# Reordering the loads of cached keys and values among the attention weights of a hybrid decoder step

### What is the reference?

```python
mk_p, mv_p = memory_kv(mem_prompt, norm_mem_g, w_xk, w_xv)     # 256 memory rows, 1024x1024 weights
y = concat([o_a, o_b]) @ w_out                                  # token mixer's output
x = x + y

def cross_attention(h, mem_k, mem_v, w_xq, w_xo):
    q = (h @ w_xq).reshape(Bn, L, X_HEADS, X_HD)                # 4 heads of 256
    s = einsum("blhd,bmhd->bhlm", q, mem_k) * (X_HD ** -0.5)
    pr = softmax(s, axis=-1)
    o = einsum("bhlm,bmhd->blhd", pr, mem_v).reshape(Bn, L, D)
    return o @ w_xo

x = x + cross_attention(rms_norm(x, norm_x_g), mem_k, mem_v, w_xq, w_xo)
x = x + moe_ffn(rms_norm(x, norm_ffn_g), w_router, b_router, w1, b1, w2, b2)   # 32 experts, top 4
```

### What was edited?

The order of the loads and the slots of the last 20 of the 48 units. One key unit is issued behind each of w_out units 2 and 3 and w_xq units 0, 1 and 2, instead of five in one piece. The remaining keys, the values and w_xo follow in an order and in slots written out in a list, each ahead of a wait for the unit that had its slot. Cached value units 0 to 2 take slots 10, 6 and 7, those of the upper parts, after w_xq units 1, 2 and 3 are used. ScalarE's casts of w_xo units 0 to 2, which write these slots again, get a wait for value units 0 to 2. The first expert pairs are issued in another order, with other waits.

```diff
--- before.py
+++ after.py
@@ -53,7 +53,7 @@
 U_IN, U_XK, U_XV, U_OUT, U_XQ, U_KC, U_VC, U_XO = 0, 12, 16, 20, 24, 28, 36, 44
 PRE_UNITS = 48
 SPLIT_UNITS = [u + i for u in (U_XV, U_OUT, U_XQ, U_XO) for i in range(4)]
-EARLY = 5
+LATE_SLOT = [SLOTS - 5 + k for k in range(5)] + [4, 5, 0] + [10, 6, 7] + [1, 2, 3] + [11, 12] + [13, 14, 4, 5]
 
 
 IN_BASE = [512, 1024, 2560, 0, 1536, 2048]
@@ -315,15 +315,7 @@
 
         def unit_slot(u):
 
-            if u < U_KC:
-                return u % PRE
-            if u < U_KC + EARLY:
-                return SLOTS - EARLY + u - U_KC
-            if u < U_XO - EARLY:
-                return (u - EARLY) % PRE
-            if u < U_XO:
-                return SLOTS - EARLY + u - (U_XO - EARLY)
-            return (U_KC + u - U_XO) % PRE
+            return u % PRE if u < U_KC else LATE_SLOT[u - U_KC]
 
         def unit_fill(u):
             return sum(unit_slot(w) == unit_slot(u) for w in range(u + 1))
@@ -369,17 +361,14 @@
                     sp.wait_ge(gm_done, TT)
                     sp.wait_ge(sp_out, 16)
                     sp.wait_ge(gv_out, 16)
-                    for k in range(EARLY):
-                        load_unit(U_KC + k)
-            for n in range(PRE):
-                wait_unit_used(sp, U_KC - PRE + n)
-                load_unit(U_KC + EARLY + n)
-            for n in range(EARLY):
-                wait_unit_used(sp, U_KC + n)
-                load_unit(U_XO - EARLY + n)
-            for n in range(4):
-                wait_unit_used(sp, U_KC + EARLY + n)
-                load_unit(U_XO + n)
+                if U_XV + PRE <= u < U_XV + PRE + 5:
+                    load_unit(U_KC + u - U_XV - PRE)
+            for u, before in ((U_KC + 5, U_OUT + 2), (U_KC + 6, U_OUT + 3), (U_KC + 7, U_XQ), (U_VC + 3, U_XQ + 1),
+                              (U_VC, U_XQ + 1), (U_VC + 4, U_XQ + 2), (U_VC + 1, U_XQ + 2), (U_VC + 5, U_XQ + 3),
+                              (U_VC + 2, U_XQ + 3), (U_VC + 6, U_KC), (U_VC + 7, U_KC + 1), (U_XO, U_KC + 2),
+                              (U_XO + 1, U_KC + 3), (U_XO + 2, U_KC + 5), (U_XO + 3, U_KC + 6)):
+                wait_unit_used(sp, before)
+                load_unit(u)
 
             def turn(i, g, first=0):
                 for j in range(first, BODY * EXP_UNITS, 2):
@@ -387,8 +376,8 @@
                     load_expert_units(sp, i * BODY, j)
 
 
-            for u, j in ((U_VC + 2, 12), (U_VC + 5, 6), (U_VC + 7, 8), (U_XO + 1, 14), (U_XO + 2, 0),
-                         (U_XO + 3, 2), (U_XO + 3, 4), (U_XO + 3, 10)):
+            for u, j in ((U_VC + 3, 10), (U_VC + 5, 12), (U_XO, 6), (U_XO + 1, 8), (U_XO + 2, 0),
+                         (U_XO + 3, 2), (U_XO + 3, 4), (U_XO + 3, 14)):
                 wait_unit_used(sp, u)
                 load_expert_units(sp, 0, j)
             turn(0, 0, first=SLOTS)
@@ -687,6 +676,7 @@
                 act_e.wait_ge(pv_ps, c + 1)
                 a.copy(oT[:, c, 0:SEQ], ps[c % 3][:, 0:SEQ]).then_inc(pv_done_a, 1)
             for i in (12, 13, 14):
+                act_e.wait_ge(kv_used, DECB + i - 11)
                 upper_unit(i)
             act_e.wait_ge(kv_used, 2 * DECB)
             a.copy(o_x, ps[4][:, 0:MEM]).then_inc(ox_done, 1)
```

### Where does the old version spend its time?

The page is one execution under the profiler, slowest core; times in us unless marked ns, Lnnn a source line. Parts: engine busy times, 40 slices in busy tenths (PEclk is TensorE's granted clock), DMA queues, the critical chain, the costliest instruction groups (busy, mean ns, idle before and its releaser), DMA issues.

```text
span 1297.1 us, 16693 instructions
## 1 busy us (share of the span) xinstructions
PE 1189.5 (92%) x6756; PEld 602.3 (46%) x6756; DVE 405.0 (31%) x815; ACT 228.9 (18%) x356; POOL 56.7 (4%) x81
## 2 busy tenths in 40 slices
PE   7999998969399999999999999999999999999985
PEld 5778797948343434434343343423333333334231
DVE  3655666346812121221213212121213212121203
ACT  4342233221311111111011111101111111111012
POOL 5202001010300000000000000000000000000000
PEclk9999999998699999999999999999999999999998
DMA  9832397498579999999999999999999999999992
GB/s 314 257 106 89 108 293 259 162 334 315 222 281 429 427 427 428 428 428 428 428 428 428 428 428 428 428 428 428 428 428 428 429 428 428 428 428 428 429 428 96
DMA packets 79860, 467.04 MB, mean 360 GB/s; under 512 B 4368, under 2 KB 50992, under 8 KB 55024
## 3 DMA queue, kind: packets, MB, share of 16 engines
q1 hardware_dynamic: 72816, 455.36, 85.7%
q0 software_dynamic: 1616, 6.65, 1.6%
q10 hardware_dynamic: 5392, 4.54, 1.1%
HBM read 460.84 MB, written 5.70 MB: 360 GB/s over the span
## 4 chain that ended last, share of the span: by engine, by line
PE 67%; DMA 25%; DVE 4%; ACT 3%; issue 1%; SPq 0%; DVEq 0%; ACTq 0%
PE bank L1639 22%; DMA ring<-w 22%; PE bank L1673 13%; PE bank L1289 9%; PE bank L1614 5%; PE bank L1594 5%; PE bank L1456 4%; PE bank L1444 2%; PE bank L1658 1%; DMA ring<-w_xo 1%; DMA ring<-w_out 1%; ACT rest L743 1%; DVE split L968 1%; ACT split L637 1%; ACT rest L727 1%
## 5 line engine op out<-in xcount | busy, mean ns | idle before, releaser
L1639 PE MATMUL bank<-ring,rest 128*64 128x512 f32 x2048 | 453.8, 594 | 16.8 <-DMA ring<-w 15.2
L1639 PEld LDWEIGHTS bank<-ring,rest 128*64 128x64 f32 x2048 | 143.8, 137 | 306.7 <-issue 262.4
L1673 PE MATMUL bank<-ring,rest 128*64 128x512 f32 x1024 | 226.8, 595 | 16.4 <-ACT rest L743 16.4
L1225 DVE TENSOR_SCALAR rest<-bank 128x512 f32<-128x512 f32 x32 | 22.1, 692 | 509.3 <-PE bank L1639 509.3
L1673 PEld LDWEIGHTS bank<-ring,rest 128*64 128x64 f32 x1024 | 70.7, 137 | 151.1 <-issue 127.9
L1204 DVE TENSOR_TENSOR rest<-rest,bank 128x512 f32<-128x512 f32 (+1 forms) x102 | 66.9, 680 | 220.2 <-PE bank L1614 220.1
L1289 PE MATMUL bank<-rest,ring 128*128 128x288 f32 (+1 forms) x512 | 124.9, 404 | 8.6 <-DMA ring<-w_in 8.6
L1289 PEld LDWEIGHTS bank<-rest,ring 128*128 128x128 f32 x512 | 97.8, 192 | 33.1 <-DMA ring<-w_in 8.6
L739 ACT ACTIVATE rest<-rest 128x512 f32<-128x512 f32 x32 | 20.2, 631 | 498.0 <-DVE rest L1225 498.0
L1614 PE MATMUL bank<-rest 128*128 128x512 f32 (+1 forms) x204 | 98.4, 611 | 1.3 <-ACT rest L751 1.3
L1456 PE MATMUL bank<-split 128*128 128x288 f32 x576 | 83.8, 307 | 7.6 <-DVE split L1009 4.4
(11 more groups left out here) (297 smaller groups left out, 696.5 us busy)
## 6 DMA issues: line engine op xcount, KB each, us to landing
ring<-w SPq DMA_DIRECT2D x192, 2048.0 KB, 30.3
ring<-w_in SPq DMA_DIRECT2D x12, 1024.0 KB, 12.0
ring<-k_t SPq DMA_DIRECT2D x8, 1024.0 KB, 12.6
ring<-v_c SPq DMA_DIRECT2D x8, 1024.0 KB, 6.4
ring<-w_xk SPq DMA_DIRECT2D x4, 1024.0 KB, 5.0
ring<-w_xv SPq DMA_DIRECT2D x4, 1024.0 KB, 5.0
ring<-w_out SPq DMA_DIRECT2D x4, 1024.0 KB, 8.2
ring<-w_xq SPq DMA_DIRECT2D x4, 1024.0 KB, 12.1
```

Source lines behind the costliest of these rows:

```text
L1639: last = t.matmul(out, slots[:, k, :], w[:, col], start=False, stop=(k == KT - 1))
L1673: last = t.matmul(ps[2][CAP * ds:CAP * ds + CAP, :], actT[:, at:at + CAP], w[:, b, 512 * ds:512 * ds + 512], start=(a == 0 and b == 0), st ...
```

### How long did it take before?

| | |
|---|---|
| time, median of 3 runs | 1297.99 us (1297.44 to 1299.78) |
| profiled execution, its own time | 1298.86 us |
| its span in the trace | 1297.1 us |
| TensorE busy | 1189.5 us (92%) |
| VectorE, ScalarE, GpSimd busy | 405.0, 228.9, 56.7 us |
| DMA | 467.04 MB, mean 360 GB/s |
| chain that ended last | PE 67%, DMA 25%, DVE 4%, ACT 3%, issue 1% |
| SyncE: issue of w_out units 0 to 2 | 155.12 to 171.69 us |
| SyncE: issue of five key units | 171.86 to 187.79 us |
| SyncE: w_out unit 3, then w_xq | 187.83, then 191.12 to 205.26 us |
| SyncE: issue of w_xo | 263.76 to 284.05 us |
| one ScalarE cast of a unit (L637), mean | 1904 ns |
| one VectorE subtraction of a unit (L968), mean | 2290 ns |
| granted TensorE clock, 277.4 to 294.6 us | 0.82 |
| the same, 330 to 359.2 us | 0.59 |

### What did the forecast say?

TensorE was taken to bound the kernel from output projection to experts, except where late weight units hold it, and the weight stream the expert stage. 6.2 + 7.4 = 13.6 us off 1298.0 gave 1284.4 us, range 1281.5 to 1290.0.

### Did it help?

New time over old: 0.9877, so faster.

The changed kernel takes 1282.45 us (median of 4 runs, 1281.81 to 1283.13), beside 1298.01 us for the kernel before on the same chip (1297.44 to 1299.78): ratio 0.9877, 95% interval 0.9862 to 0.9893, or 15.6 us less. Lines of the changed kernel that stand behind the edits have numbers 10 or 11 lower: L1456 is now L1446, L1530 L1520, L1536 L1526, L637 L626, L968 L958.

The account below looks back on a forecast made before the run.

Parts of the forecast that it names:

- The late w_out unit moves ahead of the keys: Output projection: last w_out unit goes out about 176.6 us, cast moves from 202.1 to about 195.2, 6.2 us gained.
- the sum: Whole kernel: 6.2 us before the query projection plus 7.4 us before the w_xo projection, 13.6 us off 1298.0.
- Only that unit was called late: Before the query projection: the last w_out unit, issued at 187.83 us behind five key units, lands at 202.1.
- the late chain ahead of the query projection: Behind the cast of the last w_out unit: the chain pays 7.05 us a pair until the query projection (224.67).
- w_xo and values earlier: Ahead of the w_xo projection: TensorE's wait falls from 7.65 to 0.6 us, start 9.8 instead of 17.2 us: 7.4 us.
- The new waits of the casts: Casts of w_xo units 0 to 2 await value units 0 to 2: 6.7 us, inside the value products' 7.1 us.
- The gain passes whole to the end: Expert stage: bound by its weight stream, but the ring is full beforehand, so TensorE's earlier gain passes whole.
- The way to slower: Values, casts and w_xo run one after another, 7.65 us wait grows to about 14, first gain lost: 1304 us; slower 0.03.

### Why was the prediction right, and what it left out?

Forecast were 1284.4 us, range 1281.5 to 1290.0; measured were 1282.45.

The main cause: two groups of weight units were issued too late for ScalarE to cast them, and each held TensorE through a chain of small operations. Issuing them earlier took 6.8 us from the stretch between the memory values and the query projection and 7.4 us from the stretch ahead of the w_xo projection; without the idle time in front of it, the query projection also ran at full clock, another 0.9 to 2.0 us. With only the key loads spread, the kernel took 1290.43 us (9.1 less than the kernel before beside it); with only the later list of loads and slots changed, 1290.49 us (8.0 less); with both, 1282.45 (15.6 less). The two parts alone add up to 17.1 us; each of the three differences is known to about 2 us either way.

1. *The late w_out unit moves ahead of the keys, TensorE's own columns then bound the stage: 6.2 us.* The mechanism was right, the size a little low: 58.85 us became 52.05, so 6.8. The columns took 3.3 us each (five of them 16.6 us), where the sum had 3.4. The last wait of TensorE for VectorE there is 0.22 us. One detail was off without effect: the unit was to land near 184 us and landed at 188.6 (issued at 177.93, 10.7 us to landing), still 7.9 us ahead of its cast. That the cast's time is the lever, and not anything else of the loads, was shown by a kernel with all loads early and that one cast made four times: 5.8 us of added casts made the stretch 5.7 us longer. The block cost the unit both its issue (SyncE was busy with the five keys until 187.79 us, so it went out 9.9 us later) and its transfer (14.3 us to land, 10.7 behind a single key unit). The Trainium skill says in DMA: Bandwidth & Descriptors, section Queues, rings and completion order, "On each SDMA engine descriptors are consumed in ring order"; the trace agrees: a unit issued right behind five key units took 14.3 us to land, against 10.7 behind one, and its cast stopped waiting once it was issued ahead of four of them.

2. *Only that unit was called late.* This step was incomplete. With it alone moved ahead of the block, the kernel took 1293.63 us and 4.3 of the 6.8 us were gained: w_xq unit 0 was now the first behind the block, and its cast waited 2.5 us. It had been late all along, hidden by the unit in front of it. Spreading the five keys brought the rest: with that as the only edit the stretch took 52.05 us.

3. *The clock was not in the sum.* The sum was 13.6 us and 15.6 were measured; in the two traces this term, 1.96 us, is the larger part of what lacked. The prediction priced the late chain ahead of the query projection as time only. The query projection ran at a granted clock of 0.91 after waits of 2.95 and 1.42 us (25.1 us), at 0.95 to 0.96 in a second trace of the same kernel and in two variants with nearly the same waits (24.0 to 24.3 us), and at 1.00 in all three kernels whose wait there was 0.21 or 0.22 us (23.1 to 23.2 us). In the first trace of the kernel before the clock was 1.00 from 201 to 222.5 us and 0.65 from 222.5 to 226.1 us, where the two waits lie. The Trainium skill, TensorE: Matmul & The Clock Gate, section What's actually happening, says that the clock gate is set "based on how busy the PE has been recently"; these figures agree. The load traffic is not the cause: 187 GB/s went with a clock of 1.00 and 259 GB/s with 0.95.

4. *w_xo and values earlier, the casts tied to the first three value products: the projection starts 9.8 us after the value products instead of 17.2.* Right in mechanism and size: 9.81 us, against 17.22. All value units were issued by 252.8 us, before the cached scores ended at 257.5. The new waits of the casts, the one thing in the change that could cost, fit as worked out: three casts of 5.51 us in all began at 270.70 us and ended at 276.2, the value products at 276.7. The clock behind this wait was left out too, and here it gave less. In the four traces with the old wait (7.5 to 8.0 us) the first 72 matmuls of the w_xo projection took 11.15, 11.57, 12.43 and 12.52 us; in the four without it 11.20 to 11.31 us, still at a clock of only 0.85 to 0.86. So the long wait gone was worth between nothing and 1.3 us more, 0.28 us in the two traces compared here.

5. *The gain passes whole to the end, because the ring is full before the experts start.* Right: from routing to the last combine it was 932.62 us before and 932.64 after. In both kernels the weight stream stands still on the full ring for some 16 us (348 to 363 us before, 332 to 348 after), resumes when TensorE frees slots, and from then on moves about 428 GB/s until its last transfers. So it resumes as much earlier as TensorE does. The stage is bound by that stream, as was said, but TensorE meets the bound late: it starts with a full ring, its first wait for an expert transfer comes at 795 us of 1281, and all such waits together are 14.1 us. That an earlier first load of the experts is not what pays was shown by holding the first eight pairs back: the stream started 37 us later, lost its standstill instead, and 2.7 us reached the end.

6. *The way to slower, values or w_xo late behind the spread keys.* It did not come about; TensorE waited for no transfer between the memory values and the experts.

Together: 6.80 + 1.96 + 7.41 + 0.28 - 0.02 = 16.43 us gained by stages, less 0.89 us by which the stretch ahead of the change happened to be longer in that trace, is 15.54. The 0.89 is within the scatter of these starts over the eight traces (166.7 to 168.5 us). The 1.96 and the 0.28 are clock terms of one trace each; other traces of the same waits give 0.9 to 1.1 us for the first and up to 1.3 us for the second.

### What carries over to other kernels?

When a tuned kernel waits for a transfer, look at what was issued just ahead of it and is needed later: five 1 MB units in one piece, needed 60 us later, made the unit behind them land some 14 us later (at 202.1 against 188.6 us, the first in a trace whose stretch began 0.9 us earlier), and with one key unit between every two needed ones no cast there waited for a transfer. Then look for the second unit in the same shadow, since moving the first alone gave 4.3 of 6.8 us. Ask for the granted clock of the stretch behind an idle TensorE: here waits of 2.2 to 4.4 us cost another 0.9 to 2.0 us, and one of 7.5 to 8.0 us between nothing and 1.3 us, so it is a range and not a fixed price.

### What did the hardware show that was not expected?

The granted clock after the same waits was not the same each time: 0.91 in one trace of the kernel before and 0.95 in another, with 2.95 and 1.42, and 2.92 and 0.99 us of waits ahead, so a loss of 1.96 and of 1.06 us against the full clock. Even waits of 0.79 and 1.42 us were followed by 0.95. And a wait nearly twice as long need not cost more: behind 7.5 us the 72 matmuls of the w_xo projection took 11.15 us, no longer than behind 0.49 us (11.20 to 11.31), but behind 7.8 and 8.0 us they took 12.43 and 12.52. Why the loss differs is open. Last, the stream of expert weights runs at about 428 GB/s for some 900 us, and its first load could still start 37 us later at a cost of 2.7 us: what that took away was the time in which the stream stood still or moved little ahead of the experts.
